# PEER expert tail of an encoder block on eight cores: joint u|v gathers in one ring of five against separate u and v gathers in two rings

## The edit

u rows and v rows are gathered by separate indirect DMAs of 1 MB, from the same DRAM array seen as rows of 8 KB (number 2e for u, 2e+1 for v). u has a ring of 11 slots (three over the old buffers of the split weights, eight over the weight ring), v a ring of five slots in other places that are no longer used by then. Twelve u gathers are issued first, then v(j) and u(j+12) in turn, and at the end v tiles alone; v of tile 31 stays in two column halves. A u slot comes free with its dot, which now writes its products over the u rows themselves, a v slot with its sum. TensorE works in the order spread(i), expert_sum(i-12). ScalarE takes the gelu of tile i at once and sets z of tile i-8 behind it. VectorE writes row numbers for u and for v. Besides, some events (sums, logarithms, gates) now share one semaphore where they had one each; the order of the work there is the same.

```diff
@@ -57,7 +57,9 @@
 RING = 8
 SPLITS = 3
-UV_RING = RING // 2 + 1
+U_RING = 11
+V_RING = 5
+LEAD = 12
 NEAR = 240
 Z_RING = 4
 MARKS = 6
...
@@ -65,8 +67,6 @@
 PAIRS = OWN // 2
 X_PARTS = 3
 TILES = WAVES * PAIRS
-SPLIT = 2
-WHOLE = TILES - SPLIT
 LIGHT = (3, 2, 2, 2, 3, 2, 2, 2)
...
@@ -146,15 +150,18 @@
         w_slot = [place(f"w_slot{s}", [P, D]) for s in range(RING)]
         w_hi = [place(f"w_hi{s}", [P, 1024], F32R) for s in range(SPLITS)]
         w_lo = [place(f"w_lo{s}", [P, 1024], F32R) for s in range(SPLITS)]
-        uv_slot = [place(f"uv_slot{s}", [P, 2 * D], at=at_ring + s * 2 * D * 4) for s in range(UV_RING)]
-        assert at_ring + UV_RING * 2 * D * 4 <= cursor[0]
+        at_cuts = at_ring + RING * D * 4
+        u_slot = [place(f"u_slot{s}", [P, D], at=at_cuts + s * D * 4) for s in range(U_RING - RING)] \
+            + [place(f"u_slot{U_RING - RING + s}", [P, D], at=at_ring + s * D * 4) for s in range(RING)]
+        assert at_cuts + (U_RING - RING) * D * 4 <= cursor[0]
         at_tok = cursor[0]
         tok_hi, tok_lo = place("tok_hi", [P, KC, NEAR], F32R), place("tok_lo", [P, KC, NEAR], F32R)
         tok_f = place("tok_f", [P, KC, 2, OWN])
-        junk = place("junk", [P, D], at=at_tok)
         xp = place("xp", [X_PARTS * OWN, D], F32R, at=at_tok + D * 4)
+        v_slot = [place(f"v_slot{s}", [P, D], at=at_tok + b * D * 4) for s, b in enumerate((2, 3, 0))]
+        assert at_tok + 4 * D * 4 <= cursor[0]
         at_hid = cursor[0]
         hid = place("hid", [P, KC, L])
...
...
@@ -181,6 +188,7 @@
         eq = place("eq", [P, 2, TOPK, TOPK])
         eqv = place("eqv", [P, 2, TOPK, TOPK])
         e_wide, g_wide = place("e_wide", [P, WAVES, 2 * GROUPS, TOPK]), place("g_wide", [P, WAVES, 2 * GROUPS, TOPK])
+        v_slot.append(place("v_slot3", [P, D]))
         assert cursor[0] <= at_hid_end
         cursor[0] = at_sq
         top = place("top", [P, 2, TOPK])
...
@@ -194,15 +202,17 @@
         gates_e = place("gates_e", [P, WAVES, TOPK])
         g_sum, g_inv = place("g_sum", [P, WAVES]), place("g_inv", [P, WAVES])
         expert_f = place("expert_f", [P, WAVES, TOPK])
-        expert = place("expert", [P, WAVES, PAIRS], U32)
+        u_rows, v_rows = place("u_rows", [P, TILES], U32), place("v_rows", [P, TILES], U32)
         gate_t = place("gate_t", [P, WAVES, PAIRS, 2])
-        last_rows = place("last_rows", [P, 2, SPLIT], U32)
         last_parts = place("last_parts", [P, 2], U32)
         dot, act_t = place("dot", [P, TILES, 2]), place("act_t", [P, TILES])
         z = place("z", [P, Z_RING, 2 * OWN])
+        at_x2 = cursor[0]
         x2 = place("x2", [P, GC])
         x_rest = place("x_rest", [P, GC])
         x_cut = [place(f"x_cut{n}", [P, GC], F32R) for n in range(X_PARTS)]
+        assert cursor[0] - at_x2 >= D * 4
+        v_slot.append(place("v_slot4", [P, D], at=at_x2))
         out_sb = place("out_sb", [P, GC])
         sel_high = place("sel_high", [X_PARTS * OWN, PAIRS // 2, GROUPS, 2, TOPK], F32R)
...
...
@@ -435,38 +440,54 @@
             pool.wait_ge(ev["xp_pool"], 2 * GROUPS)
             half_rows = a["experts"].rearrange("n (b d) -> (n b) d", b=2)
-            for i in range(TILES):
-                wave, u = i // PAIRS, i % PAIRS
-                if u == 0:
-
-                    pool.wait_ge(ev["idx_ready"], wave + 1)
+            quarter_rows = a["experts"].rearrange("n (b d) -> (n b) d", b=4)
+
+            def gather_u(i):
+
+                if i % PAIRS == 0:
+
+                    pool.wait_ge(ev["idx_ready"], i // PAIRS + 1)
                 if i == 0:
                     pool.wait_ge(ev["cut_used"], len(CUTS))
-                elif i < UV_RING:
-
-                    pool.wait_ge(chunk_used, N_CHUNKS - RING + 2 * i)
-                else:
-
-                    pool.wait_ge(ev["uv_used"], i - UV_RING + 1)
-                if i < WHOLE:
-                    pool.indirect_dma_start(uv_of(i)[:], None, a["experts"],
-                                            bass.IndirectOffsetOnAxis(ap=expert[:, wave, u:u + 1], axis=0)) \
-                        .then_inc(uv_landed[i % UV_RING], 16)
-                else:
-                    if i == WHOLE:
-                        pool.wait_ge(ev["last_rows_ready"], 2)
-                    pool.indirect_dma_start(uv_of(i)[:, 0:D], None, half_rows,
-                                            bass.IndirectOffsetOnAxis(ap=last_rows[:, 0, i - WHOLE:i - WHOLE + 1], axis=0)) \
-                        .then_inc(uv_landed[i % UV_RING], 16)
-            for s in range(SPLIT - 1):
-                pool.indirect_dma_start(uv_of(WHOLE + s)[:, D:2 * D], None, half_rows,
-                                        bass.IndirectOffsetOnAxis(ap=last_rows[:, 1, s:s + 1], axis=0)) \
-                    .then_inc(v_landed[s], 16)
-            quarter_rows = a["experts"].rearrange("n (b d) -> (n b) d", b=4)
+                elif U_RING - RING <= i < U_RING:
+
+                    pool.wait_ge(chunk_used, N_CHUNKS - U_RING + 1 + i)
+                elif i >= U_RING:
+
+                    pool.wait_ge(ev["dot_done"], 2 * (i - U_RING) + 2)
+                pool.indirect_dma_start(u_slot[i % U_RING][:], None, half_rows,
+                                        bass.IndirectOffsetOnAxis(ap=u_rows[:, i:i + 1], axis=0)) \
+                    .then_inc(u_landed[i % U_RING], 16)
+
+            def v_slot_free(j):
+
+                if j % PAIRS == 0:
+                    pool.wait_ge(ev["v_idx_ready"], j // PAIRS + 1)
+                if j == 0:
+
+                    pool.wait_ge(ev["dot_done"], 2)
+                elif j >= V_RING:
+
+                    pool.wait_ge(ev["v_used"], j - V_RING + 1)
+
+            def gather_v(j):
+
+                v_slot_free(j)
+                pool.indirect_dma_start(v_slot[j % V_RING][:], None, half_rows,
+                                        bass.IndirectOffsetOnAxis(ap=v_rows[:, j:j + 1], axis=0)) \
+                    .then_inc(v_landed[j % V_RING], 16)
+
+            for i in range(LEAD):
+                gather_u(i)
+            for j in range(TILES - 1):
+                gather_v(j)
+                if j + LEAD < TILES:
+                    gather_u(j + LEAD)
+            v_slot_free(TILES - 1)
             pool.wait_ge(ev["last_parts_ready"], 2)
             for b in range(2):
-                pool.indirect_dma_start(uv_of(TILES - 1)[:, D + b * D // 2:D + (b + 1) * D // 2], None, quarter_rows,
+                pool.indirect_dma_start(v_slot[(TILES - 1) % V_RING][:, b * D // 2:(b + 1) * D // 2], None, quarter_rows,
                                         bass.IndirectOffsetOnAxis(ap=last_parts[:, b:b + 1], axis=0)) \
                     .then_inc(part_landed[b], 16)
...
@@ -677,22 +698,31 @@
             act.wait_ge(ev["z_zeroed"], 1)
-            for i in range(WAVES * PAIRS):
-                wave, u = i // PAIRS, i % PAIRS
+
+            def gated(j):
+
+                wave, u = j // PAIRS, j % PAIRS
                 if u == 0:
                     act.wait_ge(ev["g_spread"], wave + 1)
+                act.wait_ge(ev["gelu_ready"], j + 1)
+                if j >= Z_RING:
+
+                    act.wait_ge(ev["v_used"], j - Z_RING + 1)
+                act.activation(z[:, j % Z_RING, OWN - 1:OWN + PAIRS:PAIRS], gate_t[:, wave, u, :], ACT.Copy,
+                               scale=act_t[:, j:j + 1]).then_inc(ev["z_ready"], 1)
+
+            for i in range(TILES):
                 act.wait_ge(ev["dot_done"], 2 * i + 2)
                 act.activation(act_t[:, i:i + 1], dot[:, i, 0:1], ACT.Gelu_apprx_tanh, bias=dot[:, i, 1:2]).then_inc(ev["gelu_ready"], 1)
-                act.wait_ge(ev["gelu_ready"], i + 1)
-                if i >= Z_RING:
-                    act.wait_ge(ev["uv_used"], i - Z_RING + 1)
-                act.activation(z[:, i % Z_RING, OWN - 1:OWN + PAIRS:PAIRS], gate_t[:, wave, u, :], ACT.Copy,
-                               scale=act_t[:, i:i + 1]).then_inc(ev["z_ready"], 1)
                 if i == 1:
                     act.preload_act_table_set("natural_log_exp_and_others")
                     gate_exponent(1)
                     act.preload_act_table_set("gelu_apprx_tanh_and_others")
+                if i >= LEAD - Z_RING:
+                    gated(i - LEAD + Z_RING)
+            for j in range(TILES - LEAD + Z_RING, TILES):
+                gated(j)
         @block.vector
...
@@ -984,17 +1013,16 @@
             def take_experts(w):
                 bank = full(dve, f"E{w}")
-                dve.tensor_copy(expert[:, w, :], bank[:, 0:PAIRS]).then_inc(ev["idx_ready"], 1)
+                tiles = slice(w * PAIRS, (w + 1) * PAIRS)
+                dve.tensor_scalar(u_rows[:, tiles], bank[:, 0:PAIRS], 2.0, None, ALU.mult).then_inc(ev["idx_ready"], 1)
+                dve.tensor_scalar(v_rows[:, tiles], bank[:, 0:PAIRS], 2.0, 1.0, ALU.mult, ALU.add).then_inc(ev["v_idx_ready"], 1)
                 if w == WAVES - 1:
-                    for half in range(2):
```

(118 more changed lines are left out.)

## The computation

```python
def chunk(xc):                                   # xc: normalised tokens, D_MODEL = 2048
    q = (xc @ w_query).reshape(PEER_CHUNK, PEER_HEADS, 2, PEER_KEY_DIM // 2)
    s = jnp.einsum('chpk,pnk->chpn', q, sub_keys).astype(jnp.float32)
    s1, i1 = lax.top_k(s[:, :, 0], PEER_TOPK)    # 8 heads, top 16 of 128 keys, twice
    s2, i2 = lax.top_k(s[:, :, 1], PEER_TOPK)
    ...                                          # top 16 of the 256 sums: expert numbers e, scores sc
    g = jax.nn.softmax(sc, axis=-1)
    u = expert_u[e]                              # 128 rows of 2048 for each token
    v = expert_v[e]
    a = jax.nn.gelu(jnp.einsum('cd,chkd->chk', xc, u).astype(jnp.float32))
    return jnp.einsum('chk,chkd->cd', (g * a).astype(xc.dtype), v)
h = h + peer_ffn(rms_norm(h, norm2_g[l]), ...)
```

## Baseline

| what | value |
|---|---|
| time, median of 3 (lowest to highest) | 620.75 us (620.56 to 621.42) |
| profiled execution: span of the slowest core | 615.7 us (all cores 613.5 to 615.7) |
| PE / DVE / ACT / POOL busy | 74% / 36% / 21% / 14% of the span |
| DMA moved | 204.71 MB, mean 333 GB/s |
| DMA queue q0 (GpSimd's, gathers among them) | 121.64 MB, 57.3% of the 16 engines' span |
| DMA queue q1 (SyncE's) | 82.68 MB, 40.3% |
| gather of a tile of u and v, x30 | 0.94 us on POOL, 24.4 us from issue to landing |
| dot of half a tile on DVE, x64 | 1.22 us |
| chain that ended last | DMA 66%, PE 22%, DVE 4% |

### Profiler output for the unedited kernel

The page is one execution under the profiler, slowest core; times in us unless marked ns, Lnnn a source line. Parts: engine busy times, 40 slices in busy tenths (PEclk is TensorE's granted clock), DMA queues, the critical chain, the costliest instruction groups (busy, mean ns, idle before and its releaser), DMA issues.

```text
span 615.7 us, 6151 instructions; the slowest of 8 cores (613.5 to 615.7 us)
## 1 busy us (share of the span) xinstructions
PE 452.8 (74%) x2464; PEld 203.9 (33%) x2464; DVE 221.8 (36%) x400; ACT 129.3 (21%) x223; POOL 86.1 (14%) x127
## 2 busy tenths in 40 slices
PE   1949998699998889776657555754786766676766
PEld 0626554256555455442112002222231212121211
DVE  3603312352234856464000001321953434333344
ACT  4403112331325544441000003001210101010101
POOL 2400122100101003011101003020121111111120
PEclk9878998889999999888657557565575555655555
DMA  8999999999999999999999999999999999999994
GB/s 235 335 344 343 334 331 344 339 344 339 328 342 340 342 327 348 334 336 335 347 341 342 323 341 341 338 352 347 339 344 336 343 340 341 341 346 334 351 333 161
DMA packets 25056, 204.71 MB, mean 333 GB/s; under 512 B 3102, under 2 KB 3520, under 8 KB 4420
## 3 DMA queue, kind: packets, MB, share of 16 engines
q0 software_dynamic: 12528, 121.64, 57.3%
q1 hardware_dynamic: 12500, 82.68, 40.3%
HBM read 204.05 MB, written 0.26 MB: 332 GB/s over the span
## 4 chain that ended last, share of the span: by engine, by line
DMA 66%; PE 22%; DVE 4%; issue 3%; SPq 2%; ACT 1%; POOLq 0%; POOL 0%; DVEq 0%; ACTq 0%
DMA w_slot<-in_weights 47%; DMA uv_slot<-in_experts,expert 16%; PE kv L1084 6%; DMA uv_slot<-in_experts,last_rows 3%; PE kv L1093 3%; PE mid L1404 3%; PE kv L1391 3%; PE side L1068 2%; PE kv L1068 1%; DVE w_lo L714 1%; ACT w_hi L497 1%; PE mid L1103 1%; DVE junk L1035 1%; SPq L347 1%; PE kv L1344 1%
## 5 line engine op out<-in xcount | busy, mean ns | idle before, releaser
L714 DVE TENSOR_TENSOR w_lo<-w_slot,w_hi 128x1024 fp32r<-128x1024 f32 x64 | 77.0, 1241 | 122.7 <-ACT w_hi L497 122.7
L1035 DVE CUSTOM_DVE_ANT_0 junk<-uv_slot,kv 128x1024 f32<-128x1024 f32 x64 | 75.6, 1219 | 116.9 <-DMA uv_slot<-in_experts,expert 88.8
L497 ACT ACTIVATE w_hi<-w_slot 128x1024 fp32r<-128x1024 f32 x64 | 65.3, 1051 | 123.4 <-DMA w_slot<-in_weights 121.1
L1084 PE MATMUL kv<-w_hi,tok_hi 128*128 128x512 f32 (+1 forms) x192 | 65.8, 425 | 7.9 <-ACT w_hi L497 7.8
L389 POOL DMA_DIRECT2D w_slot<-in_weights x52 | 28.0, 539 | 277.9 <-PE side L1068 81.9
L1084 PE MATMUL kv<-w_hi,tok_lo 128*128 128x512 f32 (+1 forms) x192 | 63.0, 411 | 0.0
L1404 PE MATMUL mid<-uv_slot,z 128*32 128x512 f32 x256 | 60.6, 1031 | 1.6 <-DMA uv_slot<-in_experts,last_rows 1.6
L1093 PE MATMUL kv<-w_lo,tok_hi 128*128 128x512 f32 (+1 forms) x192 | 57.9, 411 | 2.8 <-DVE w_lo L714 2.6
L1391 PE MATMUL kv<-xp,sel_high 96*128 96x512 f32 x64 | 37.5, 709 | 28.8 <-DVE dot L1035 28.8
L453 POOL DMA_INDIRECT uv_slot<-in_experts,expert x30 | 28.3, 943 | 166.9 <-PE mid L1404 125.3
L1391 PE MATMUL kv<-xp,sel_low 96*128 96x512 f32 x64 | 35.2, 670 | 22.1 <-DVE dot L1035 22.1
(11 more groups left out here) (232 smaller groups left out, 290.3 us busy)
## 6 DMA issues: line engine op xcount, KB each, us to landing
w_slot<-in_weights SPq DMA_DIRECT2D x76, 1024.0 KB, 20.8
w_slot<-in_weights POOLq DMA_DIRECT2D x52, 1024.0 KB, 18.0
hid<-in_hid SPq DMA_DIRECT2D x4, 544.0 KB, 10.9
uv_slot<-in_experts,expert POOLq DMA_INDIRECT x30, 24.4
out_h<-out_sb SPq DMA_DIRECT2D x1, 256.0 KB, 2.2
rpb<-in_rpb SPq DMA_DIRECT2D x1, 224.0 KB
subk<-in_subk SPq DMA_DIRECT2D x1, 128.0 KB
ident<-in_ident SPq DMA_DIRECT2D x1, 64.0 KB, 12.7
```

The source lines that it names most:

```text
L497: act.activation(w_hi[i % SPLITS][:], w_slot[n % RING][:, first:first + 1024], ACT.Copy).then_inc(ev["hi_ready"], 1)
L714: dve.tensor_tensor(w_lo[i % SPLITS][:], w_slot[n % RING][:, first:first + 1024], w_hi[i % SPLITS][:].bitcast(F32), ALU.subtract).then_inc ...
L1035: dve.tensor_tensor_reduce(junk[:, half], uv_of(i)[:, half], kv[:, half], 1.0, 0.0, ALU.mult, ALU.add, dot[:, i, b:b + 1]).then_inc(ev["do ...
L1084: ins = pe.matmul(kv[0:size, base + 512 * h:base + 512 * (h + 1)], tok[:, k, first:first + size], hi[:, 512 * h:512 * (h + 1)], start=k == ...
```

## On the chip

The edit hardly moved the run time (+0.44%).

The changed kernel took 623.14 us (median; 622.55 to 624.27) beside 620.55 us (619.84 to 621.42) for the kernel before in the same series: a ratio of 1.0044, 95% interval 1.0033 to 1.0055. It is slower, by 2.6 us.

The account below looks back on a forecast made before the run. The core's DMA queues were taken to bound the kernel, with bytes unchanged, pieces free and no gap at the start. Only the end's saving counted: 620.75 - 0.7 = 620.1 us, range 617.5 to 623.5.

Parts of the forecast that it names:

- pieces of 8 KB cost nothing: In the DMA queues, a 16 KB row fetched as two of 8 KB runs at the whole rows' rate, 341 GB/s: no cost.
- The start: First sum, behind twelve dots, ends near 475 us; the sixth v gather comes 4 us ahead of the drain: no gap.
- The end: After the last landing only half the last sum, about 1.2 us, follows: 611.6 instead of 612.3 us, 0.7 us saved.
- The rival that was named, queues run dry at the end: Five v slots let queues run dry in the last 37 us: 2 to 3 us lost, 623 us; slower given 0.28.

## Review

### Why the prediction was wrong

The prediction was 620.1 us, within 617.5 to 623.5, no difference as the likeliest. The time lies within the range, but the kernel became slower by 0.44%, beyond what its interval leaves open.

**The main cause: rows of 16 KB were fetched as two rows of 8 KB, and the core is bound by how long its DMA engines need.** The old kernel with nothing altered but this, each tile gathered as a u half and a v half (so with twice as many gathers) into the same slots in the same order, was slower by 0.58% (interval 0.38 to 0.77%), as much as the changed kernel or a little more (0.44%, interval 0.33 to 0.55%). With four gathers of 4 KB rows it was slower by 1.51%. From 450 to 600 us the engines are busy for 0.99 of the time before and after, but move 336.8 instead of 341.1 GB/s: a row of u and v holds an engine for 763 ns in one piece and for 773 ns in two. Of these 10 ns only 1 is the completion of the added gather; the rest is in the row packets themselves, 761.6 ns for one of 16 KB against 2 x 385.6 ns for two of 8 KB. 3,840 rows were cut; over 16 engines, 10 ns for each make 2.4 us; the kernel lost 2.6 us.

**The step that failed** was "pieces of 8 KB cost nothing". It was taken from one stretch of 33.8 us whose tiles were partly whole and partly halves already, at 341 GB/s. Only 3.1 of its 11.5 MB came in pieces of 8 KB, so a price of 1.3% would have changed it by 0.1 us, which landings cannot show. In the sum, this term stood at nothing and came to about 2.4 us. The trace of before held a hint: the weight stream has rows of 8 KB and moved 338 GB/s at a share of 1.00, while the gathers of 16 KB moved 341 GB/s at 0.99. Divided by the share, that is 338 against 344; afterwards the gathers moved 336 to 338. But the hint is not safe. On another chip the weight stream's 8 KB packets took 386.4 ns, which is 772.8 for two against 772.2 for one of 16 KB in the gathers, so there the same comparison shows no price, and yet on a chip of the same speed gathers of halves took 2 x 392.0 ns.

This DMA price also agrees in direction with the Trainium skill, "DMA: Bandwidth & Descriptors", section "Why small descriptors are slow (HBM only)": each packet has a fixed cost inside the engine and each descriptor carries its own metadata. On the same page of the Trainium skill, "Specifications" puts the least transfer for full rate at 512 B; by that alone pieces of 8 KB and 4 KB would be free, and the runs with them say otherwise, by 0.58 and 1.51%.

**The start: right.** It was forecast that the first sum, now behind twelve dots, would end near 475 us, just in time for the sixth v gather. It ended at 470.8 us, the gather went out at 471.1 us, and the queues were busy for 0.98 of 470 to 480 us. So it came with more room than forecast. (The forecast spoke of 4 us between this gather and the drain of the queues; its own times, 475 and 481.74 us, lie 6.7 us apart.) With a lead of eight tiles instead of twelve the ratio to the kernel before was 1.0049, that of the changed kernel within its interval.

**The end: 0.7 us were forecast, none came.** The thought was that v tiles that arrive one by one, 3.1 us apart, leave only half a sum behind the last landing. But v of tile 30 landed 2.5 us before the last part of tile 31, the two sums again ran as one block (4.1 us; 4.4 before), and from the weight load that the last landing releases to the end of the span it is 5.1 us in the mean of the eight cores, before and after.

**The rival that was named, queues run dry at the end: wrong.** It would have given about the time that was measured, but by another cause. It put the kernel at 623 us, and that 623.1 us were measured is luck. In the changed kernel the queues are busy for 0.99 to 1.00 of 590 to 605 us on the eight cores. With the last seven v tiles put into free u slots, so that their gathers waited for no sum, they waited in the queue instead, and the kernel stayed 0.49% slower than the one before.

**What stays open.** Halving the rows also doubles the number of gathers. The run that was to part the two, two gathers of 64 whole rows, became 16.7% slower by something else: there a packet of 16 KB took 1,164 ns instead of 772. Against the number of gathers speaks that a completion takes only 9 ns of an engine, 1 ns for each cut row, that GpSimd's issuing leaves the engines at 0.99, and that the time is found in the row packets; whether more gathers under way lengthen the packets of each was not tried. Nor is it shown why a piece costs 10 to 14 ns more, in the engine or in HBM. What the new order is worth by itself was not measured apart; the intervals of the changed kernel and of the old order with halves overlap.

### What to carry to other kernels

Where the DMA engines are busy for 0.99 of a stretch, as here, a changed lead and an earlier issue brought nothing that could be measured; look instead at what each piece costs an engine. A stretch of 34 us with a quarter of its bytes in small pieces cannot show a price of 1.3%. Comparing stretches of one trace that differ in row size, by GB/s divided by the busy share, showed the price on one chip and little or nothing of it on another, so before you call a cut free, run the old kernel with the cut alone. Two arrays that are always fetched by the same index belong side by side in one row, fetched once.

### What the runs showed of the hardware

- From 4 to 16 KB the size of a piece still counts: 774, 786 and 816 ns of an engine for 16 KB in one, two and four pieces, with eight cores streaming.
- The added time lies in the packets of the pieces (on the first chip 761.6 ns for 16 KB, 2 x 385.6 ns for the same in 8 KB), and hardly in completions, which take 9 ns each.
- Two gathers into partitions 0 to 63 and 64 to 127 ran at 218 GB/s from 450 to 600 us on the slowest core, where one gather over 128 partitions ran at 335 to 339, with engines just as busy. This is what the Trainium skill's "SBUF — State Buffer" has, in "Door 1: The DMA port swizzle (why `[64,N]` ≈ `[32,N]`)": 64 partitions reach only half of the ports, with an asymptote of about 218 GB/s; and "Can I just issue two DMAs to hit both halves?" answers no. The trace agrees on seven of the eight cores, with 218 to 227 GB/s; the eighth moved 265 GB/s, above that asymptote.
- The chips differ by 1% on the same kernel (620.6 us on one, 627.3 us on two others), with the weight stream at 339 and 336 GB/s: more than the change itself is worth, so a rate is compared with one from the same chip or one that is seen to be its equal.
